# Delta rule and linear attention joined without a barrier, with new buffer places

**Profiler page.** The page is one execution under the profiler, slowest core; times in us unless marked ns, Lnnn a source line. Parts: engine busy times, 40 slices in busy tenths (PEclk is TensorE's granted clock), DMA queues, the critical chain, the costliest instruction groups (busy, mean ns, idle before and its releaser), DMA issues.

```text
span 1599.7 us, 29996 instructions; the slowest of 8 cores (1588.9 to 1599.7 us)
## 1 busy us (share of the span) xinstructions
PE 1429.8 (89%) x9435; PEld 837.7 (52%) x9480; DVE 1006.6 (63%) x1804; ACT 793.2 (50%) x1943; POOL 302.5 (19%) x300
## 2 busy tenths in 40 slices
PE   3989878878885799999989999998999999999997
PEld 2658545556553355555545555544555544554543
DVE  3887648877885377887842323334677665665668
ACT  3786646657664588888851332334421321320345
POOL 2322254555542000000002112212001000100000
PEclk9997789989997899999989999999999999999999
DMA  8600221131117112423495112209904214314125
GB/s 161 174 1 2 44 28 28 41 54 28 28 41 109 43 43 65 106 54 80 86 188 121 36 60 79 66 18 181 248 14 61 38 21 53 47 20 53 21 37 201
DMA packets 94291, 111.31 MB, mean 70 GB/s; under 512 B 6382, under 2 KB 77550, under 8 KB 94070
## 3 DMA queue, kind: packets, MB, share of 16 engines
q0 software_dynamic: 44768, 37.28, 17.3%
q1 hardware_dynamic: 47556, 71.27, 15.2%
q10 hardware_dynamic: 1816, 0.85, 0.2%
HBM read 115.62 MB, written 31.04 MB: 92 GB/s over the span
## 4 chain that ended last, share of the span: by engine, by line
PE 56%; DVE 4%; issue 3%; ACT 2%; DMA 1%; DVEq 0%; POOL 0%; ACTq 0%; POOLq 0%; SPq 0%
PE pb L115 55%; DMA wsl<-w_ffn_in 1%; PE pb L118 1%; DVE Sb L132 1%; DVE gtmp L124 1%; ACT L121 1%; DVE khT L124 1%; ACT fE L121 0%; DVE obT L124 0%; DVE cvf L132 0%; ACT jk L121 0%; ACT obT L121 0%; DVE xr L124 0%; ACT eNB L121 0%; DVE kt L124 0%
## 5 line engine op out<-in xcount | busy, mean ns | idle before, releaser
L115 PE MATMUL pb<-hT,wsl 128*128 128x416 bf16 (+3 forms) x2336 | 413.1, 339 | 9.9 <-DMA wsl<-w_ffn_in 5.1
L115 PEld LDWEIGHTS pb<-hT,wsl 128*128 128x128 bf16 x2336 | 230.8, 101 | 181.9 <-issue 20.1
L121 ACT ACTIVATE preF<-pb 128x416 f32<-128x416 f32 x110 | 56.4, 522 | 277.5 <-PE pb L115 277.5
L115 PE MATMUL pb<-wsl,aT 128*128 128x512 bf16 (+1 forms) x733 | 161.5, 379 | 1.8 <-DVE aT L124 0.8
L124 DVE TENSOR_TENSOR x<-x,pb 128x512 f32<-128x512 f32 (+1 forms) x136 | 93.3, 686 | 55.9 <-PE pb L115 54.4
L115 PEld LDWEIGHTS pb<-wsl,aT 128*128 128x128 bf16 (+1 forms) x748 | 72.2, 98 | 90.6 <-issue 5.1
L124 DVE TENSOR_TENSOR aT<-gu,pb 128x416 bf16<-128x416 bf16 x110 | 61.9, 585 | 89.1 <-PE pb L115 53.0
L132 DVE SCALAR_TENSOR_TENSOR cv<-pb,pq,cv 128x384 f32<-128x384 f32 (+4 forms) x216 | 107.0, 564 | 15.1 <-ACT cv L121 15.1
L132 DVE SCALAR_TENSOR_TENSOR cvf<-preF,pw,cvf 128x2064 f32<-128x2064 f32 x44 | 104.2, 2368 | 4.6
L115 PE MATMUL pb<-hT,wfl 128*128 128x416 bf16 x320 | 75.3, 387 | 9.8 <-PEq L768 5.6
L124 DVE TENSOR_TENSOR sB<-pb,sB 128x416 f32<-128x416 f32 x40 | 23.6, 590 | 80.6 <-ACT sB L121 80.6
(11 more groups left out here) (330 smaller groups left out, 2820.2 us busy)
## 6 DMA issues: line engine op xcount, KB each, us to landing
wsl<-w_ffn_in POOLq DMA_DIRECT2D x22, 512.0 KB, 7.6
xst<-xp SPq DMA_DIRECT2D x16, 512.0 KB, 13.0
Sg<-sg SPq DMA_DIRECT2D x16, 512.0 KB, 6.1
ng_s<-Sgn SPq DMA_DIRECT2D x16, 512.0 KB, 5.0
x1d<-xr SPq DMA_DIRECT2D x16, 512.0 KB, 5.5
x<-x1d SPq DMA_DIRECT2D x16, 512.0 KB, 18.1
xr<-xp SPq DMA_DIRECT2D x15, 512.0 KB, 4.8
y_p<-preF SPq DMA_DIRECT2D x15, 512.0 KB, 2.7
```

Of the source, the lines that this page charges most:

```text
L115: return pe.matmul(out, lhsT=lhsT, rhs=rhs, start=first, stop=last)
L121: return act.activation(out=out, in_=in_, func=func, **kw)
```

**Starting point.**

- median of 3 runs: 1604.88 us (1601.7 to 1806.37)
- the profiled execution: 1601.23 us
- its span, slowest core (all cores): 1599.7 us (1588.9 to 1599.7)
- PE busy: 1429.8 us, 89%
- DVE busy: 1006.6 us, 63%
- ACT busy: 793.2 us, 50%
- POOL busy: 302.5 us, 19%
- last delta output evicted by ScalarE: from 510.66 us
- first product of the GLA stage: at 527.34 us
- last `wrb` product of the GLA stage, first product of the mix: 826.69 us, 828.10 us

**Task.**

```python
def _block(x, ...):
    h = rmsnorm(x, norm_mix)
    (qa, ka, va, za, ba, aa, qb, kb, vb, rb, lrb, gate_a, gate_b) = split(h @ w_in)
    ...                                    # causal conv, silu, l2norm of qa, ka, va
    lg_b = log_sigmoid(lrb @ w_gk2 + b_gk) / GLA_GATE_NORM
    o_a, s_a = _delta_chunked(qa, ka, va, g_a, beta_a, s_a0)   # or _delta_recurrent (decode)
    o_b, s_b = _gla_chunked(qb, kb, vb, lg_b, s_b0)            # or _gla_recurrent (decode)
    o_a = rmsnorm(o_a, onorm_a) * silu(za)
    o_b = rmsnorm(o_b, onorm_b) * silu(rb)
    x = x + (sigmoid(gate_a) * (o_a @ w_a_out) + sigmoid(gate_b) * (o_b @ w_b_out)) @ w_o
    ...                                    # the feed-forward part with its convolution

def _gla_chunk_step(S, inp):
    q, k, v, lg = inp
    Bc = cumsum(lg)
    attn = causal(einsum('bhid,bhjd,bhijd->bhij', q, k, exp(Bc_i - Bc_j)))
    o = einsum('bhcd,bhde->bhce', q * exp(Bc), S) + einsum('bhij,bhje->bhie', attn, v)
    S = S * exp(Bc[-1])[..., None] + einsum('bhcd,bhce->bhde', k * exp(Bc[-1] - Bc), v)
    return S, o
```

**Modification.** The barrier between the stages goes away. Each stage's semaphores are taken aside and cleared later: those of the front at the start of the delta stage, those of the delta stage by GpSimd in step 8 of the GLA loop. The last delta step and the tail of the one before it are written out for TensorE, ScalarE and VectorE as lists of their own, in which the decay product (`pe_pd`, `act_pd`), the first gate logits (`pe_z(0)`), three value products, the first sums and their evictions stand between the delta parts; the GLA loops begin one step later. The buffers of the GLA stage get other places, so that those written early lie where delta buffers are already dead. `wza` is asked for in step 14, the others in step 15. The stores of the delta state count on a semaphore of their own, waited for where their buffers are written again. The state `Sb` isn't set to zero; in tile 0 it is copied from PSUM, and the product with it is left out. `jkb` is dropped, and squares go to `onb`. The load of `wgb` waits for `b_pf` in place of `b_qs`.

```diff
-        def stage_end():
-            nc.all_engine_barrier()
-            nc.clear_and_free_semaphores(stage_sems)
-            stage_sems.clear()
-            nc.all_engine_barrier()
+        def take_sems():
+            taken = list(stage_sems)
+            stage_sems.clear()
+            return taken
...
         nc.all_engine_barrier()
+        front_sems = take_sems()
...
+        nc.clear_and_free_semaphores(front_sems)
...
+                if step == 14:
+                    pool.wait_ge(p_fl, 40)
+                    pool.wait_ge(p_G, 17)
+                    pool.dma_start(out=wza[:, :, :], in_=w_in_blk(ZA, 512)).then_inc(ld_za, 16)
                 if step == 15:
                     pool.wait_ge(p_kk, 17)
                     pool.wait_ge(p_kq, 17)
                     pool.wait_ge(p_kv, 17)
                     pool.dma_start(out=wv1[:, :, :], in_=w_in_blk(VB + 512, 512)).then_inc(ld_v1, 16)
-                    pool.dma_start(out=wza[:, :, :], in_=w_in_blk(ZA, 512)).then_inc(ld_za, 16)
                     pool.dma_start(out=wrb[:, :, :], in_=w_in_blk(RB, 1024)).then_inc(ld_rb, 16)
...
             for h in range(4):
-                store(sp, O["nd_p"][h], S[:, h, :])
+                sp.dma_start(out=O["nd_p"][h], in_=S[:, h, :]).then_inc(st_nd, 16)
...
+        def pe_delta_last():
+            pe_wS(16)
+            pe_z(0)
+            pe_oT(15)
+            pe_offv(16)
+            pe_dec_bc(15)
+            pe_fill_g(("v", 17, 0))
+            pe_kvo(16)
+            pe.wait_ge(d_df, 3)
+            pe.wait_ge(d_dt, 16)
+            mm(PB[0][:, 0:64], ones_f[:, :], fin[:, 0:64]).then_inc(p_df, 1)
+            pe_sums(0)
+            pe_fill_g(("v", 0, 0))
+            pe.wait_ge(d_df, 6)
+            mm(PB[0][:, 64:128], ones_f[:, :], fin[:, 0:64]).then_inc(p_df, 1)
+            pe_fill_g(("v", 17, 1))
+            pe_oT(16)
...
-            for step in range(-3, 17):
+            for step in range(-3, 16):
...
+                if U == 16:
+                    pe_pd()
...
+        def act_delta_last():
+            act_A(16, 3)
+            act_fill(15, 0)
+            act_oT(14)
+            act_A(16, 4)
+            act_sumsq_o(15)
+            act_vk(16)
+            act_Sbf(15)
+            act_u(16)
+            act_off(16)
+            act_norm_o(15)
+            act_pd(0)
+            act_dec_ks(15)
+            act_pd(1)
+            act_pd(2)
+            act_lt(0)
+            act_oT(15)
+            act_v(17)
+            act_sumsq_o(16)
+            act_norm_o(16)
+            act_sums(0)
...
+            act_v(0)
+            act_oT(16)
...
+        def dve_delta_last():
+            dve_vn(15, 0)
+            dve_B(16, 3)
...
+            dve_vn(16, 1)
+            dve_dec_dt(15)
+            dve_gq()
+            dve_S(16)
+            dve_dec_output()
+            dve_oq(16)
+            dve_on(16)
+            dve_qt(0)
+            dve_khT(0)
...
+            dve_v(17)
...
-        sp.wait_ge(st_out, n_out[0])
-        for s in range(2):
-            sp.wait_ge(st_S[s], 16 * 8)
-        sp.wait_ge(ld_gk, 32)
-        sp.wait_ge(ld_v0, 16)
-        stage_end()
...
+                if b == 0:
+                    sp.wait_ge(p_o, 17)
+                if b == 1:
+                    sp.wait_ge(st_nd, 64)
...
         def pool_gla():
-            pool.memset(Sb[:, :, :].rearrange("p h c -> p (h c)"), 0.0)
-            pool.memset(Sbb[:, :, :].rearrange("p h c -> p (h c)"), 0.0).then_inc(b_zero, 1)
...
+                    pool.wait_ge(ld_G[0], 48)
+                    nc.clear_and_free_semaphores(delta_sems)
...
         def pe_gla():
-            for h in range(4):
-                i = mm(PB[1][:, h * 16:(h + 1) * 16], wgk[0:17, h * 128:(h + 1) * 128], lrbT[0:17, DEC0:NT])
-            i.then_inc(b_pd, 1)
-            for step in range(-2, 17):
+            for step in range(-1, 17):
...
         def dve_S_b(t, half):
             dve.wait_ge(b_kv, 2 * t + 1 + half)
+            if t == 0:
+                if half == 0:
+                    dve.wait_ge(st_S[0], 128)
+                    dve.wait_ge(st_S[1], 128)
+                dve.tensor_copy(out=Sb[:, 2 * half:2 * half + 2, :].rearrange("p h c -> p (h c)"), in_=PB[6][:, :]).then_inc(b_S, 1)
+                return
...
         def pool_mix_load():
...
-            pool.wait_ge(b_qs, 16)
+            pool.wait_ge(b_pf, 1)
             pool.dma_start(out=wgb[:, :, :], in_=w_in_blk(GB, 1024)).then_inc(ld_wgb, 16)
```

More of the change, by code:

```diff
@@ L229, in build @@
         wfl = sb("wfl", [128, 8, 512], BF16)
-        ld_fl = sem("ld_fl")
+        ld_fl, d_df, st_nd = (nc.alloc_semaphore(name=x) for x in "ld_fl d_df st_nd".split())
         sb.top = m_ob
@@ L246, in build @@
         p_cvo, a_cvo = sem("p_cvo"), sem("a_cvo")
-        s_act, s_dve, s_pe, d_gall, d_df = sem("s_act"), sem("s_dve"), sem("s_pe"), sem("d_gall"), sem("d_df")
+        s_act, s_dve, s_pe, d_gall = sem("s_act"), sem("s_dve"), sem("s_pe"), sem("d_gall")
         def store(eng, out, in_):
@@ L804, in build @@
         ld_lr, ld_v0, g_lr, ld_gk = sem("ld_lr"), sem("ld_v0"), sem("g_lr"), sem("ld_gk")
+        nc.clear_and_free_semaphores(front_sems)
         m_steps = sb.top
         sb.top = m_top
-        wv1, wza = sb("wv1", [128, 8, 512], BF16), sb("wza", [128, 8, 512], BF16)
+        wv1 = sb("wv1", [128, 8, 512], BF16)
+        sb.top = m_top + 16384
         wrb = sb("wrb", [128, 8, 1024], BF16)
         m_wb = sb.top
+        sb.top = m_wb + 8192
+        wza = sb("wza", [128, 8, 512], BF16)
         sb.top = m_steps
@@ L1196, in pe_delta @@
                     pe_G(F)
[L1197 to L1200, removed]
                 if deep:
@@ L1229, in pe_delta @@
                     pe_trA(F)
-                if dec:
+                if dec and b < 15:
                     pe_dec_bc(b)
-            pe.wait_ge(d_df, 6)
-            mm(PB[0][:, 64:128], ones_f[:, :], fin[:, 0:64]).then_inc(p_df, 1)
-            pe_oT(16)
+            pe_delta_last()
         def act_decays(t):
@@ L1341, in act_fill @@
             af(obT[:, cc, c0:c0 + n], PB[7][:, 0:n], AF.Copy).then_inc(a_fl, 1)
+        def act_delta_last():
[19 more added lines that the diff above has]
+            act_sums(0)
+            act.wait_ge(p_df, 2)
+            af(fin[:, 64:128], PB[0][:, 64:128], AF.Ln, scale=1.0 / 128, bias=eps_col[:, 0:1]).then_inc(a_df, 1)
+            act.wait_ge(a_df, 1)
+            af(fin[:, 64:128], fin[:, 64:128], AF.Exp, scale=-0.5).then_inc(a_df, 1)
+            act_v(0)
+            act_oT(16)
         def act_delta():
-            for step in range(-3, 17):
+            for step in range(-3, 15):
                 R, U, Q, F, b = step, step + 1, step + 2, step + 3, step
@@ L1381, in act_delta @@
                 act_fill(step, 2)
[L1382 to L1386, removed]
+            act_delta_last()
         def dve_tm(t):
@@ L1516, in dve_dec_output @@
             tt(fin[:, 0:64], odec[:, :], odec[:, :], ALU.mult).then_inc(d_df, 1)
+        def dve_delta_last():
+            dve_vn(15, 0)
+            dve_B(16, 3)
+            dve_vn(15, 1)
+            dve_P(16, 3)
+            dve_kd(16)
+            dve_S(15)
+            dve_P(16, 4)
+            dve_oq(15)
+            dve_wT(16)
+            dve_on(15)
+            dve_dec_err(15)
+            dve_vn(16, 0)
+            dve_dec_products()
+            dve_vn(16, 1)
[7 more added lines that the diff above has]
+            dve_khT(0)
+            dve.wait_ge(a_df, 2)
+            tt(odec[:, :], odec[:, :], fin[:, 64:128], ALU.mult).then_inc(d_df, 1)
+            dve.wait_ge(d_df, 7)
+            ts(oaT[:, :, DEC0:NT], hb4(odec[:, :]), oncol[:, 0:1], ALU.mult).then_inc(d_df, 1)
+            dve_v(17)
         def dve_delta():
             dve_zero()
-            for step in range(-3, 17):
+            for step in range(-3, 15):
                 R, U, Q, F, b = step, step + 1, step + 2, step + 3, step
@@ L1527, in dve_delta @@
                     dve_vn(R, 0)
-                if R == 16:
-                    dve_dec_products()
                 if deep:
@@ L1546, in dve_delta @@
                     dve_S(R)
-                if R == 16:
-                    dve_dec_output()
                 if deep:
@@ L1581, in build @@
-        for s in range(2):
-            sp.wait_ge(st_S[s], 16 * 8)
-        sp.wait_ge(ld_gk, 32)
-        sp.wait_ge(ld_v0, 16)
-        stage_end()
-        wld, wcount, st_out, n_out = [sem("wld%d" % i) for i in range(3)], [0, 0, 0], sem("st_out"), [0]
-        sb.top = m_wb
-        wv = [wv0, wv1]
-        ltok = [sb("ltok%d" % i, [128, 512], F32) for i in range(2)]
-        eS = sb("eS", [128, 4, 128], F32)
-        eB, eNB = sb("eB", [128, 4, 128], F32), sb("eNB", [128, 4, 128], F32)
-        kt = sb("kt", [128, 4, 128], BF16)
@@ L1598, in build @@
-        khat = [sb("khat%d" % i, [128, 512], BF16) for i in range(2)]
-        vr = [sb("vr%d" % i, [128, 1024], BF16) for i in range(2)]
```

(159 more changed lines are left out.)

**Estimate beforehand.** It took TensorE's standstill at the barrier and the opening work after it as the bound: 16.8 + 11.4 - 3 - 1 = 24 us, plus 2 for the clock, 26 us, from 1604.9 to 1579 us, range 1569 to 1592.

**Outcome.** Change in run time: -1.4%.

The changed kernel takes 1578.53 us, a median of 4 runs (1578.18 to 1582.23). The kernel before took 1603.29 us, the median of its own 4 (1598.35 to 1806.37). The ratio is 0.9861, with a 95% interval from 0.983 to 0.9892. That is faster by 1.4%, or about 22 us.

The account below looks back on a forecast made before the run.

Parts of the forecast that it names:

- a sum of 26 us: Whole kernel: 16.8 + 11.4 - 3 - 1 = 24 us, plus 2 us for the clock, from 1604.9 to 1579 us.
- The step that was only half right: Barrier before linear attention: most of TensorE's 16.8 us wait is SyncE waiting 14.8 us for four delta-state stores.
- The barrier's size: Between delta stage and linear attention: removing the barrier takes its 16.8 us wait off TensorE's path.
- The opening: Before the first key transpose: 11.4 us leave; two thirds of about 8 us fill idle time, 3 us lengthen the last step.
- The clearing of the front's semaphores: Before GpSimd's first delta work: clearing them there costs about 1 us.
- The last gate weights: Their later start should cost at most 2 us; the sum takes 0.
- the 2 us for the clock: TensorE's clock no longer falls through a long pause: an estimated gain of 2 us.
- The range: Whole kernel's time: 1569 to 1592 us around the predicted 1579.
- The warned case: Last delta step: late value weights cost some 15 us, missing stores hold first state update 12; about 1606, no separate chance.

**Why the prediction was right, and where it was not.**

**The time and the sum.** The prediction said 1579 us, from a sum of 26 us; the change took the median from 1603.29 to 1578.53 us. That the time came out within 1 us is partly luck. The kernel before, its outlier of 1806.37 left out, takes 1601.7 us, 3 us less than the 1604.9 from which the sum started, and the gain from there was 23 us (22 by the ratio), some 3 us less than the sum. The two errors nearly cancel. The median core gained 27.7 us and the slowest, which sets the time, 22.7.

**The main cause.** Two things made the kernel faster. The first is the barrier between the delta stage and linear attention. In the kernel before, TensorE stood still at it for 15.4 us in the median core, and it opened only when two things had landed: the load of `wrb` that GpSimd had issued 16 to 17 us before the last transposes of the delta stage, and the four stores of the delta state, for which SyncE waited. The load is behind both. With the barriers alone in the changed kernel, nobody waiting for the stores, and the `wza` load late as it was in the kernel before, TensorE stood still for 8.8 to 14.5 us and the kernel took 1595.32 us, 16 us more than with the late load and no barrier (1579.17); by the ratios to the kernel before, each taken alongside, it is 0.997 against 0.9835. When the load of `wrb` was moved behind these barriers too, TensorE stood for 1.7 us and the time was 1580.96 us. The second cause is the opening work: put back behind the last delta step, without a barrier, it made the kernel 1588.92 us, 10.4 more than the changed one. With the barriers, their waits, the late load and the opening all put back it took 1.0005 of the time of the kernel before.

**The step that was only half right** is the reason given for the pause: that most of the 16.8 us was SyncE waiting for the four stores of the delta state. The wait was there, but the barrier had a second holder that nothing in the program names, the load of `wrb`. In the kernel before, on the slowest core:

```profile
SPq L1580 <- DMA nd_p<-S: 14.8, 1, 14.8
...
SPq L103 <- PEq L103: 1.7, 1, 1.7
```

```profile
494.07 0.89 POOL L921 DMA_DIRECT2D wrb<-w_in  x1
```

```profile
wrb<-w_in POOLq DMA_DIRECT2D x1, 2048.0 KB, 31.4
```

SyncE's wait for the stores ended at about 524 us (its last issue ended near 509.2, and it waited 14.8). It then waited another 1.7 us at the first barrier (L103), and `wrb` landed in that time, 31.4 us after 494.07, at 525.5. The work behind the barriers began at 527.3. On another core, core 7, it was the other way:

```profile
SPq L1580 <- DMA nd_p<-S: 15.4, 1, 15.4
...
SPq L103 <- PEq L103: 0.2, 1, 0.2
```

There the wait for the stores ended last, and SyncE waited 0.2 us at the barrier. On four cores the first case holds (1.0 to 1.9 us at the barrier, and SyncE's first issue behind it always 1.84 us after the landing of `wrb`), on the other four the second. The two landings lie within 2 us of each other, so either wait alone has nearly the right length. Taking one of them away therefore gains little: with nobody waiting for the stores TensorE's pause stayed, and with the stores issued only behind the barriers the kernel still took 1592.14 us, with a pause of 8.3 to 12.6 us and SyncE going on 0.87 us after the landing of `wrb` on each of the 8 cores. With the load moved away instead, the stores landed in 1.6 us and the pause was gone.

**The barrier's size.** 16.8 us was read from the slowest core. Over the 8 cores the pause was 10.4 to 16.8 us, 15.4 in the median one. The size holds for the kernel before and for no other: in the changed kernel, where `wza` is asked for a step earlier, the same barriers with all their waits cost TensorE 4.6 us in the median core, and 11.7 us with `wza` late again.

**The opening.** The prediction had 11.4 us leaving the join (the stretch between the last product of the delta stage and the first key transpose of linear attention) and 3 us coming back in the delta stage, 8.4 us in all. With the opening put back behind the last delta step, the join was 12.1 us longer and the delta stage 4.1 shorter, 8.0 us in all. The idea that idle time in the last delta step takes most of it held; the time that came back was 4.1 us and not 3. The kernel lost 10.4 us in that run; where the other 2 us lie was not settled.

**The small terms.** The clearing of the front's semaphores was put at 1 us. GpSimd's wait before its first delta work grew from 7.1 to 7.8 us, and TensorE's wait there stayed within 5.3 to 5.7 us, so nothing of it reached the end. The last gate weights were expected to cost nothing, and the stretch from the last `khT` transpose to the first product of the mix stayed at 42.4 and 42.7 us. No run isolates the 2 us for the clock. The mean granted clock of a core, as the median of each die, rose from 0.955 and 0.956 to 0.964 and 0.965, but other stretches changed as well, and the linear-attention steps behind the join took 243.7 us before and 243.3 after.

**What the sum left out** is the slowest core. In the profiled execution one core was 9.4 us behind the median when its delta stage began, in the front that the change leaves alone, and so some 5 us of the median core's gain didn't show in the time. Which core is late, and by how much, changes between executions: in the four of the changed kernel the slowest core's span was 4.0 to 11.5 us above the median one. The range had room for it.

**The warned case** was that late weights or stores hold the delta chain or the first state update. With `wza` late again and no barrier the kernel took 1579.17 us, with a join of 1.5 to 1.7 us, so this cost nothing that can be measured.

**What to carry to other kernels.**

A barrier's price is not in its line but in what is in flight when the engines meet: read the landings of all DMAs in the DMA view, GpSimd's own weight loads above all, and not only the wait that the profile names. A wait can have two holders that end together: taking away the one that the view names shows whether another stands behind it. If a barrier has to stay, issue long prefetches behind it; here that gave back most of its cost (1580.96 us against 1595.32, and 1579.17 without a barrier). The opening work of a stage is worth moving into the chained last step of the stage before it, where about two thirds of it was free (12.1 us left the join, 4.1 us came back).

**What the runs showed of the hardware that was not expected.**

**The barrier of all engines holds for GpSimd's loads.** No wait in the program names these loads at that place. With two barriers and nobody waiting for a store, SyncE went on 0.93 us after the landing of the last load issued by GpSimd, on all 8 cores; with the stores moved behind the barriers it was 0.87 us, again on all 8. Which instruction of the barrier waits isn't shown by any run. The Trainium skill, page "PSUM — Partial Sum Buffer", section "Engine vs sequencer instructions", says of the drain instruction that it waits for the engine to go fully idle; no run here shows whether the barrier uses one.

**Small stores suffer under large loads.** The four nd_p stores of 64 KB, issued by SyncE, took 14.2 us to land with `wza` and `wrb` in flight, and 1.6 us with `wrb` held back, as medians of the four and in both cases on core 0. The Trainium skill, page "DMA: Bandwidth & Descriptors", section "SWDGE vs HWDGE vs iDMA", says that both kinds of queue feed the same 16 engines and that each engine takes its inner queues in turn; the two numbers agree with sharing of this kind.

**Constant loads issued by ScalarE seem to hold it.** In the front stage ScalarE issues a row of small loads. The timelines of two cores of the changed kernel's profiled execution, core 4 first:

```profile
47.52 0.49 ACTq L177 DMA_DIRECT2D oncol<-onorm_a  x1
48.04 0.46 ACTq L178 DMA_DIRECT2D oncol<-onorm_b  x1
48.65 1.05 ACT L119 ACTIVATE cv<-pb,pq 128x384 f32<-128x384 f32 x2 [5.09 <-PE pb L113]
```

Core 5, the slowest:

```profile
50.05 2.64 ACTq L177 DMA_DIRECT2D oncol<-onorm_a  x1
52.72 2.22 ACTq L178 DMA_DIRECT2D oncol<-onorm_b  x1
55.10 1.05 ACT L119 ACTIVATE cv<-pb,pq 128x384 f32<-128x384 f32 x2 [10.84 <-issue]
```

The same issue takes 0.46 us on one core and 2.22 on the other, and ScalarE stood idle for 10.84 us before the eviction on core 5, against 5.09 on core 4. This goes with the late start of that core's delta stage, 198.8 us. Over the 80 cores of the ten profiled executions ScalarE's longest idle time in this part (38 to 70 us) runs from 4.6 to 13.6 us, and in 8 of the ten the core with the longest has the latest start of the delta stage. That it is the cause was not tried.
